# Expert queries for all 256 tokens at once, with the root of the norm divided out of the scores

## The diff under test

- The query weights are loaded once (two halves, each followed by the keys) and each matmul covers 256 tokens instead of 128. It runs on x times the gain, without the root of the mean square (`begun`), made half by DVE and half by ACT. ACT takes the root in the expert layer's own block.
- In layer 1 two more columns of the matmul carry the shift through the same weights, and GpSimd adds root times that to each query chunk.
- A small matmul turns the root into a column per token half, and ACT divides the scores by it while it empties them.
- Scores are made for heads 0 to 3 (both token halves) behind query chunk 8, and for heads 4 to 7 behind the first up block. `select(0)` ranks its first eight chunks when the first scores are there, and the other eight when the second are.
- The normalised input `k.h` is still made, now while the queries run.
- EXP_AFTER, CHOICE_AFTER, PAIR_FROM, PAIR_STEP and GATES_FROM change: the first twelve pairs are taken by ACT behind up blocks 24, 26, ..., 46 (before 15, 18, ..., 48), gates start at 56 (before 52), and 48 pairs are left for the down blocks.

```diff
-GATES_FROM = 52
+GATES_FROM = 56
 EARLY_PAIRS = 12
-PAIR_FROM, PAIR_STEP = 15, 3
-EXP_AFTER = (5, 43)
-CHOICE_AFTER = (20, 53)
+PAIR_FROM, PAIR_STEP = 24, 2
+EXP_AFTER = (13, 49)
+CHOICE_AFTER = (28, 57)
...
@@ GpSimd @@
+                if shift is not None:
+                    ch = Chain(pool, k.pool_step)
+                    shifted = tmp[:, :, :].rearrange("p a t -> p (a t)")[:, 0:TOK]
+                    for c in range(NC2):
+                        pool.wait_ge(k.act_emptied.sem, k.act_emptied.at(c + 1))
+                        if c:
+                            pool.wait_ge(tilted.sem, tilted.at(c))
+                        ch.then(nc.gpsimd.tensor_scalar(shifted, root, query_shift[:, c:c + 1], None, ALU.mult))
+                        nc.gpsimd.tensor_tensor(qt[:, c, :], qt[:, c, :], shifted, ALU.add).then_inc(tilted.sem, 1)
...
@@ TensorE @@
-                        ins = nc.tensor.matmul(k.bank[c % 4][:, 0:P], w[:, kk, (c % 2) * P:(c % 2 + 1) * P],
-                                               k.h[:, kk, tt * P:(tt + 1) * P], start=kk == 0, stop=kk == KD - 1)
+                        ins = nc.tensor.matmul(k.bank[c % 4][:, 0:TOK + SHIFT], w[:, kk, (c % 2) * P:(c % 2 + 1) * P],
+                                               begun[:, kk, :], start=kk == 0, stop=kk == KD - 1)
...
+                    for n in range(4 * half, 4 * half + 4):
+                        tt, low = n // 2 % 2, HALF * half + 4 * (n % 2)
...
-                for tt in range(TT):
-                    for c in range(NC2):
-                        query(tt, c)
-                    score(tt)
+                query(0)
+                root_columns()
+                for c in range(1, HALF + 1):
+                    query(c)
+                score(0)
+                for c in range(HALF + 1, NC2):
+                    query(c)
...
-                for e in range(2):
-                    up(e)
+                up(0)
+                score(1)
+                up(1)
...
@@ VectorE @@
+                    if tt == 0:
+                        dve.wait_ge(k.keyed.sem, k.keyed.at(2))
+                        rank(tt, range(HALF))
+                        dve.wait_ge(k.keyed.sem, k.keyed.at(6))
+                        rank(tt, range(HALF, NC2))
+                    else:
+                        rank(tt, range(NC2))
...
-                for tt in range(TT):
-                    half = slice(tt * P, (tt + 1) * P)
-                    ch.then(nc.vector.reciprocal(inverse[:, half], root[:, half]))
-                    for kk in range(KD):
-                        nc.vector.scalar_tensor_tensor(k.h[:, kk, half], k.x[:, kk, META + tt * P:META + (tt + 1) * P],
-                                                       gain[:, kk:kk + 1], inverse[:, half], ALU.mult, ALU.mult)\
-                            .then_inc(scaled.sem, 1)
-                dve.wait_ge(k.keyed.sem, k.keyed.at(4))
+                for kk in range(0, KD, 2):
+                    nc.vector.tensor_scalar(begun[:, kk, 0:TOK], k.x[:, kk, META:], gain[:, kk:kk + 1], None, ALU.mult)\
+                        .then_inc(by_dve.sem, 1)
+                dve.wait_ge(k.rooted.sem, k.rooted.at(1))
+                ch(nc.vector.reciprocal(inverse, root))
...
```

More of the change, by code:

```diff
@@ L94, in plan @@
     unit = 0
-    for name, chunks in (("in1", 10), ("v1", 4), ("ki", 1), ("in1g", 8), ("projab", 4), ("out1", 4), ("wq1", 8), ("keys1", 1), ("wq1", 8), ("keys1", 1),
+    for name, chunks in (("in1", 10), ("v1", 4), ("ki", 1), ("in1g", 8), ("projab", 4), ("out1", 4), ("wq1a", 4), ("keys1", 1), ("wq1b", 4), ("keys1", 1),
                          ("uv1", 0), ("in2", 14), ("in2g", 4), ("glu", 1), ("ssmout", 2), ("mlout", 4), ("out2", 4),
-                         ("wq2", 8), ("keys2", 1), ("wq2", 8), ("keys2", 1), ("uv2", 0)):
+                         ("wq2a", 4), ("keys2", 1), ("wq2b", 4), ("keys2", 1), ("uv2", 0)):
         PHASE[name] = len(LOADS)
@@ L807, in add_residual, with project_and_square @@
     return evac
-def project_and_square(k, src, gate, sq, root, held=None):
+def project_and_square(k, src, gate, sq, held=None):
     nc = k.nc
@@ L836, in _ @@
             total(KD - 2)
-            total(KD - 1).then_inc(k.probs_ready.sem, 1)
+            total(KD - 1)
         @block.vector
@@ L878, in peer_layer @@
     NC2 = 2 * PH
-    PASS = PH + 1
+    LEAD = 2 * (PH // 2 + 1)
+    HALF = NC2 // 2
+    SHIFT = 0 if shift is None else 2
     GROUP, BUF = 4, 4
@@ L901, in peer_layer @@
         htok = sb("h_tokens", [P, D])
+        by_token = sb("root_by_token", [P, TT])
+        query_shift = sb("query_shift", [P, NC2])
         tmp = sb("expert_act", [P, 3, DENSE])
@@ L936, in peer_layer @@
         root, inverse = k.choice[:, 0, :], k.choice[:, 1, :]
-        scaled = k.dve_emptied
-        normed = scaled if shift is None else k.sq_ready
+        begun = flat[:, 0:KD * (TOK + SHIFT)].rearrange("p (k t) -> p k t", t=TOK + SHIFT)
+        by_dve, by_act, tilted = k.dve_emptied, k.qk_ready, k.weights_ready
+        scaled = k.sq_ready
+        normed = scaled if shift is None else k.recip_ready
         down_bank = lambda i: k.bank[5 + i // 3][:, (i % 3) * DENSE:(i % 3 + 1) * DENSE]
@@ L958, in _ @@
             def _(sp):
-                refill(k, sp, 2 * PASS + 2 * NB, None,
-                       [(k.tile_ready, 2 * c + 2) for c in range(PH)] + [(k.scored, 4)]
-                       + [(k.tile_ready, NC2 + 2 * c + 2) for c in range(PH)] + [(k.scored, 8)]
+                refill(k, sp, LEAD + 2 * NB, None,
+                       [(k.tile_ready, 2 * c + 2) for c in range(PH // 2)] + [(k.scored, 4)]
+                       + [(k.tile_ready, 2 * c + 2) for c in range(PH // 2, PH)] + [(k.scored, 8)]
                        + [(k.pre, e + 1) for e in range(NB)]
@@ L983, in _, with query @@
             def _(pe):
-                def query(tt, c):
+                def query(c):
+                    piece = c // 2 + c // HALF
                     if c % 2 == 0:
-                        arrived(k, pe, PASS * tt + c // 2)
-                    w = chunk(k, PASS * tt + c // 2).rearrange("p (k n) -> p k n", k=KD)
-                    pe.wait_ge(k.act_emptied.sem, k.act_emptied.at(NC2 * tt + c - 3))
+                        arrived(k, pe, piece)
+                    w = chunk(k, piece).rearrange("p (k n) -> p k n", k=KD)
+                    pe.wait_ge(k.act_emptied.sem, k.act_emptied.at(c - 3))
@@ L990, in query @@
                     for kk in range(KD):
                         if c == 0:
-                            pe.wait_ge(normed.sem, normed.at(KD * tt + kk + 1))
-                        ins = nc.tensor.matmul(k.bank[c % 4][:, 0:P], w[:, kk, (c % 2) * P:(c % 2 + 1) * P],
-                                               k.h[:, kk, tt * P:(tt + 1) * P], start=kk == 0, stop=kk == KD - 1)
-                    ins.then_inc(k.tile_ready.sem, 1)
[L997 to L1005, removed]
+                            started = (by_dve, by_act)[kk % 2]
@@ new lines, in query, with root_columns @@
+                            pe.wait_ge(started.sem, started.at(kk // 2 + 1 + (kk % 2 and SHIFT // 2)))
+                            if kk == 0 and SHIFT:
+                                pe.wait_ge(by_act.sem, by_act.at(1))
+                        ins = nc.tensor.matmul(k.bank[c % 4][:, 0:TOK + SHIFT], w[:, kk, (c % 2) * P:(c % 2 + 1) * P],
+                                               begun[:, kk, :], start=kk == 0, stop=kk == KD - 1)
+                    ins.then_inc(k.tile_ready.sem, 1)
+                def root_columns():
+                    pe.wait_ge(k.rooted.sem, k.rooted.at(1))
+                    for tt in range(TT):
+                        ins = nc.tensor.matmul(k.bank[4][:, 2 * tt:2 * tt + 2], root[0:1, tt * P:(tt + 1) * P], k.ones[0:1, 0:2],
+                                               start=True, stop=True)
+                    ins.then_inc(k.turned.sem, 1)
@@ new lines, in score @@
+                def score(half):
+                    arrived(k, pe, (half + 1) * (PH // 2 + 1) - 1)
+                    keys = chunk(k, (half + 1) * (PH // 2 + 1) - 1).rearrange("p (c n) -> p c n", n=NKEYS)
+                    ready = k.act_emptied if shift is None else tilted
+                    pe.wait_ge(ready.sem, ready.at((half + 1) * HALF))
+                    if half == 0:
+                        pe.wait_ge(k.inverted.sem, k.inverted.at(1))
+                    for n in range(4 * half, 4 * half + 4):
+                        tt, low = n // 2 % 2, HALF * half + 4 * (n % 2)
+                        pe.wait_ge(k.keyed.sem, k.keyed.at(n - 3))
+                        for c in range(low, low + 4):
+                            ins = nc.tensor.matmul(k.bank[4 + n % 4][:, (c % 4) * P:(c % 4 + 1) * P],
@@ L1014, in up @@
                 def up(e):
-                    arrived(k, pe, 2 * PASS + e)
+                    arrived(k, pe, LEAD + e)
                     pe.wait_ge(k.geld.sem, k.geld.at(e - 3))
```

(90 more changed lines are left out.)

7 lines of the change are left out of this document (2 added, 5 removed).

## What the kernel has to compute

```python
def rmsnorm(x, g):
    y = xf * lax.rsqrt(jnp.mean(xf * xf, axis=-1, keepdims=True) + EPS)
    return (y * g).astype(x.dtype)
def modulate(h, shift, scale):
    return h * (1 + scale[:, None, :]) + shift[:, None, :]

def peer_ffn(h, w_q, sub_keys, u, v):      # h: (256, 1024); u, v: (16384, 1024)
    qh = (h @ w_q).reshape(t, 8, 2, 128)                          # queries
    s = jnp.einsum('thcd,hcnd->thcn', qh, sub_keys)               # scores on 2 x 128 keys a head
    s1, i1 = lax.top_k(s[:, :, 0], 16)
    s2, i2 = lax.top_k(s[:, :, 1], 16)
    cand = s1[..., :, None] + s2[..., None, :]
    cand_idx = i1[..., :, None] * 128 + i2[..., None, :]
    top_s, pos = lax.top_k(cand.reshape(t, 8, 256), 16)
    eidx = jnp.take_along_axis(cand_idx, pos, axis=-1)            # 16 experts a head and token
    g = jax.nn.softmax(top_s, axis=-1)
    pre = jnp.einsum('cd,chkd->chk', hc, u[ec])
    coef = gc * jax.nn.gelu(pre)
    return jnp.einsum('chk,chkd->cd', coef, v[ec])
```

## Where the time went without the edit

| | |
|---|---|
| median of 3 runs | 2021.77 us (2018.32 to 2023.06) |
| profiled execution, its own time | 2013.21 us |
| span in its profile | 2011.4 us |
| PE / PEld busy | 1916.3 us (95%) / 1797.1 us (89%) |
| DVE busy | 1283.9 us (64%) |
| ACT / POOL busy | 475.5 us (24%) / 356.2 us (18%) |
| memory read | 600.14 MB, 300 GB/s over the span |
| first expert layer | queries 306.2 to 369, up blocks from 372.7, flip at 964.6, up to about 995 us |
| second expert layer | queries from 1328.6 us to the end |

### Profiler output for the unedited kernel

How to read it: one execution, slowest core, us unless ns; L and a number is a source line. 1 busy time by engine, 2 the same in 40 slices (tenths; PEclk the granted TensorE clock), 3 DMA queues, 4 the chain that set the end, 5 groups by cost and what they waited for, 6 DMA issues and landing times. The chain is left out here.

```text
span 2011.4 us, 33313 instructions
## 1 busy us (share of the span) xinstructions
PE 1916.3 (95%) x12949; PEld 1797.1 (89%) x12949; DVE 1283.9 (64%) x3204; ACT 475.5 (24%) x1641; POOL 356.2 (18%) x304
## 2 busy tenths in 40 slices
PE   4999999999999999999899988899999999999998
PEld 3887789999999999999888566789999999999998
DVE  5449423889889854444489974218997889644443
ACT  2004302223544400000211023112225444100001
POOL 0000000022332321221000640000222323212120
PEclk7999999999999999999999998999999999999999
DMA  9952247899999999999444120258999999999995
GB/s 357 401 214 105 84 147 251 270 401 391 371 400 377 398 411 413 415 413 413 177 147 147 63 94 1 105 193 289 354 413 364 393 373 402 408 414 414 414 414 218
DMA packets 123357, 604.95 MB, mean 301 GB/s; under 512 B 14588, under 2 KB 16796, under 8 KB 83136
## 3 DMA queue, kind: packets, MB, share of 16 engines
q1 hardware_dynamic: 90832, 379.62, 49.4%
q0 software_dynamic: 30800, 222.07, 27.6%
q10 hardware_dynamic: 1568, 1.12, 0.2%
HBM read 600.14 MB, written 2.62 MB: 300 GB/s over the span
## 5 line engine op out<-in xcount | busy, mean ns | idle before, releaser
L1020 PE MATMUL bank<-h,ring 128*128 128x160 f32 x4096 | 571.3, 299 | 0.4 <-DMA ring<-in_ut 0.4
L1020 PEld LDWEIGHTS bank<-h,ring 128*128 128x128 f32 x4096 | 559.2, 190 | 1.0 <-DMA ring<-in_ut 0.9
L1046 PE MATMUL bank<-expert_coef,ring 128*128 128x160 f32 x4096 | 559.0, 299 | 0.9 <-DMA ring<-in_uv 0.7
L1046 PEld LDWEIGHTS bank<-expert_coef,ring 128*128 128x128 f32 x4096 | 556.9, 190 | 3.1 <-DMA ring<-in_uv 2.1
L978 POOL DMA_INDIRECT expert_rows<-in_uv,pair_index x192 | 280.9, 1463 | 1283.0 <-DVE pair_sum L1269 476.2
L1262 DVE CUSTOM_DVE_ANT_0 expert_rows<-expert_rows,h_tokens 128x1024 f32<-128x1024 f32 x192 | 234.3, 1221 | 235.7 <-DMA expert_rows<-in_uv,pair_index 235.5
L1269 DVE SCALAR_TENSOR_TENSOR pair_sum<-expert_rows,pair_coef,pair_sum 128x1024 f32<-128x1024 f32 x192 | 245.8, 1280 | 56.3 <-ACT pair_coef L1165 55.0
L1163 ACT ACTIVATE pair_act<-pair_dot 128x1 f32<-128x1 f32 x192 | 38.4, 200 | 544.6 <-DVE pair_dot L1262 544.3
L993 PE MATMUL bank<-h,ring 128*128 128x128 f32 x1024 | 117.7, 278 | 6.1 <-ACT h L1172 3.8
L993 PEld LDWEIGHTS bank<-h,ring 128*128 128x128 f32 x1024 | 117.1, 194 | 7.0 <-issue 7.0
L1378 DVE TENSOR_SCALAR work<-const,choice 128x128 f32<-128x128 f32 x320 | 101.9, 340 | 0.8 <-DVE picked L1368 0.8
(11 more groups left out here) (383 smaller groups left out, 1994.8 us busy)
## 6 DMA issues: line engine op xcount, KB each, us to landing
ring<-in_ut SPq DMA_DIRECT2D x256, 512.0 KB
ring<-in_uv SPq DMA_DIRECT2D x256, 512.0 KB
ring<-in_dense SPq DMA_DIRECT2D x96, 1024.0 KB
ada<-in_ada POOLq DMA_DIRECT2D x16, 1024.0 KB, 12.3
ada<-in_ada SPq DMA_DIRECT2D x8, 1024.0 KB, 17.6
expert_rows<-in_uv,pair_index POOLq DMA_INDIRECT x192
bias_rows<-proj_t POOLq DMA_DIRECT2D x1, 1536.0 KB, 5.3
x<-in_x_t SPq DMA_DIRECT2D x1, 1024.0 KB, 8.5
```

The costliest lines, as they stand in the source:

```text
L1020: ins = nc.tensor.matmul(k.bank[e % 4][:, 0:DENSE], w[:, kk, :], k.h[:, kk, GATHERED:TOK], start=kk == 0, stop=kk == KD - 1)
L1046: ins = nc.tensor.matmul(down_bank(i), w[:, i * P:(i + 1) * P], A[:, e, :], start=False, stop=e == NB - 1, skip_group_check=True)
```

## On the chip

The edit cost 3.2% of the run time.

The changed kernel took 2083.24 us (median of 4 runs, 2081.12 to 2085.75) against 2020.59 us before (4 runs, 2018.32 to 2023.06). The ratio is 1.0321 with a 95% interval of 1.0306 to 1.0336: 62.7 us slower. The forecast was 2065 us with a range of 2036 to 2080.

The account below looks back on a forecast made before the run. TensorE was taken to bound both expert layers. Two layers of 17 (up-block stand) + 7 (flip) - 2 (saved start waits) gave +44 us on 2021.8, about 2065 us, range 2036 to 2080; slower 0.87.

Parts of the forecast that it names:

- TensorE gains almost nothing from wide queries: Queries of both layers: half as many records at 0.232 instead of 0.115 us cost the same; only start waits saved, about 2 us a layer.
- VectorE's twelfth dot comes 19 us later: VectorE in select(0): half the ranking and all candidates wait for scores near 373.5 us; twelfth dot moves from 487.2 to about 506 us.
- ScalarE, in order behind block 46, holds TensorE at block 50 until then: Up blocks: TensorE may run four blocks ahead of ScalarE, ends block 50 near 487 us, stands about 19 us; net +17 us a layer.
- 2 us of stall at the gates before: Gates of the kernel before: TensorE's 2 us stall there was set against the new 19 us stand, giving +17 us a layer.
- TensorE stands 7 us at each flip: End of each layer: last gather released three blocks (6.7 us) ahead of the flip, needs 15.2 us; TensorE stands some 7 us.
- The strongest way to the other side: VectorE has unseen slack, pairs keep ahead of ScalarE, only the saved start waits count: 2015 us; faster was given 0.09.
- The middle case: Between the forecast and the other side: only one of the two TensorE stalls appears, giving near 2035 us.

## Review

### Why the prediction was partly right, and where it was wrong

Forecast were +44 us, measured were +62.7. The main cause of the measured outcome is the new places of ScalarE's work among the up blocks: put into the otherwise unchanged kernel they cost 56.7 us. The new queries cost 30.9 us with the old places, but on top of the new places only some 6. Of the places, the line of the twelve early pairs (behind every second block, 24 to 46) alone cost 37.9 us and the other four constants together 36.2; these two don't add up to 56.7 either. Spacing the pairs by three blocks again in the changed kernel took back 21.9 us.

A pair is one gathered set of 128 expert rows: VectorE takes its dot product, ScalarE the gelu of it at a fixed place of its program, and VectorE adds the weighted row. VectorE gets from its first weighted add to the twelfth dot in 71 us (415.98 to 487.29 before, and the same within 0.1 us in every run). From block 24 to block 50, the last that TensorE may begin while ScalarE stands behind block 46, lie 26 blocks of 2.23 us, or 58 us. The missing 13 us are a stand of TensorE in each layer: ahead of the gates it stood 13.8 and 14.1 us in the two layers with the pairs moved alone, and 12.6 and 13.8 with all places moved. From 15 to 52, as before, lie 37 blocks or 83 us, which is enough.

**That TensorE gains almost nothing from wide queries: right in direction, too small.** The forecast was 2 us a layer from the waits at the start. The queries were busy 112.4 us instead of 117.7 and idle 1.7 instead of 6.1, and the third up block began 3.7 us (first layer) and 3.5 us (second) sooner after the mean-square matmuls. Little of this can have reached the end: TensorE only came sooner to the place where it waits for VectorE.

**That VectorE's twelfth dot comes 19 us later because half the ranking and all candidates wait for the second scores: right in size, incomplete in cause.** It came 16.0 us later in the first layer and 20.6 in the second, and VectorE ran on to it almost without gaps, as forecast. But the late ranking is one of two causes of which either alone brings most of it: with new queries and old places the dot is 13.4 and 15.7 us late, with old queries and new places 15.3 and 15.1. The forecast had no term for the second. With the new places VectorE, when it is early, has to wait for ScalarE on the way: with the old queries, 8.5 us for the exp that stands behind block 13, and 13.1 us for the first pair's coefficient behind block 24 with the pairs moved alone. In the changed kernel the late ranking hides these waits: VectorE comes so late to both places that it waits at neither. So a kernel in which the ranking no longer waited for the second scores was only 16.2 us faster than the changed one, and still 50 us slower than the kernel before.

**That ScalarE, in order behind block 46, holds TensorE at block 50 until then: the right mechanism, and the step that failed in size.** The forecast took 17 us a layer: 19 us of stand less 2 us of stall at the gates before. From the third up block to the first gates, four more blocks (8.9 us) taken off, the first layer lost 24.3 us (147.5 us instead of 114.2) and the second 27.7. Counted from the third up block the dot was 19.7 and 24.1 us later; the forecast's own terms give 19 + 2 = 21. It then let TensorE lose 4 us less than that, while TensorE lost 4.6 and 3.5 us more. Before, the gates came 4.9 us behind the twelfth dot. In the changed kernel they came 18.5 us behind it: 0.9 us until TensorE went on, six blocks (13.4 us), 2.4 us because these ran at a lower clock, and 1.7 us of stall at the gates. Only 8.9 us of the difference are the four more blocks. The forecast had block 50 end near 487 us; in the kernel before it ended at about 486 (an estimate: two blocks before 490.5 us), and the 2 us saved at the start take it to 484. The 2 us of stall should not have been taken off, since 1.7 us remained in both layers.

The stand comes in pieces of up to 5.5 us with two to four blocks between, where the clock is granted only in part: 64 records took 11.17 us where 8.9 are usual, at a mean clock of 0.80; the 96 behind the last wait took 15.81 instead of 13.4, at 0.84. Only what follows the last wait lengthens the layer (2.4 us here); the slow blocks between waits use up time that would have been waited.

The Trainium skill says in "TensorE: Matmul & The Clock Gate", Part 1, that the array's clock has two levels, 1.2 and 2.4 GHz, and that idling puts it back to the lower. The trace agrees: 0.50 of full speed, which is 1.2 GHz, in the 2.1 us behind the flip's wait of 8 us, and 1.00 in the 19 us ahead of it.

**That TensorE stands 7 us at each flip, as the last gather is released after 118 instead of 112 blocks: right, a little small.** It stood 8.0 and 9.0 us. From issue to finished sum the first layer took 13.7 us, less than the 15.2 before, as forecast, but the issue came 5.8 us ahead of the stop and not 6.7. The work behind ran at half clock for a while; from the first down block to the layer's end the first layer took 10.2 us more and the second 11.8. Taking the release back to 112 blocks made the changed kernel 12.4 us faster rather than 22. The weights of the down blocks then came late: 7.1 us of waits instead of 1.5, which is about half of what was missing. The memory path is full in this stage (415 GB/s, share 1.02), so gathers can't be drawn together for nothing.

**The sum.** Forecast were 22 us a layer (17 + 7 - 2); the profiled layers took 30.6 and 35.7 us more. The stand's term fell short by 7 and 11 us and the flip's by 3 and 5; the saving at the start was 1.7 and 1.5 us larger than forecast. None of the terms held a price for the slower clock. Up and down records together were busy 18.5 us longer for the same work. What of that was in the way of the end wasn't isolated by a run. The range, 2036 to 2080, left no room for both large terms erring alike.

**The strongest way to the other side,** that the pairs keep ahead of ScalarE, did not occur in any run with these places. The middle case, that only one of the two stalls appears, near 2035 us, was too cheap: with the flip's wait removed the changed kernel took 2070.9 us, and with the pairs' line alone, which brings no wait at the flip, the kernel before took 2057.2.

**What stays open.** How much of the 30.9 us of the new queries is the late ranking isn't shown: the early ranking was run with the new places alone. In the trace of the new queries with old places VectorE waits 21.3 us for the second scores, which is all the lateness that its dot has and more.

### What to carry to other kernels

When work of a late engine is spread by hand over an in-order program, compare the span that the places leave with the time that the other engine needs for its chain, first wait to last; each wait in the program of the middle engine holds both sides. Before one such chain is blamed on one cause, look for a second wait that would take its place: in the changed kernel, ranking without the wait for the second scores gave 16 us and wider spacing of the pairs 22, and the two causes of VectorE's lateness were not additive. A pace that is counted in blocks from the start of a phase ends later when items are added to the phase, so the last item's release must be checked against the point that waits for it.

### What the runs showed of the hardware

Many short stands went with more busy time than one long one, in one profile of each kernel. The changed kernel stood 38.6 us before up blocks in pieces up to 5.5 us, and its up records were busy 587.3 us; with the pairs three blocks apart one stand of 12.8 us a layer came at the gates and the up records were busy 575.3 us, against 571.3 before. Of these 12 us between the two, 8.1 are left over all of TensorE's matmuls (1936.3 against 1928.2 us busy). With one stand of 12 us among the up blocks themselves (new queries, old places) they were busy 578.6 us.

In the first layer GpSimd's two operations for each query chunk took 0.93 and 0.73 us, against 3.5 us for the chunk on TensorE, and no wait of TensorE for them shows in the profile. A 258-column f32 record went through in 0.220 us (128 of them in 28.17 us), so a column cost 0.85 ns, against 0.88 for 128 columns (256 records in 28.75 us, in the fastest of the four passes).
